# Rounded three-pass products for the gates, branches and output of a hybrid layer, with the attention columns done first

### Which function is being tuned?

```python
h = _rms(x, norm_mix[l]) * (1.0 + sc_m) + sh_m              # 512 x 1024
proj = h @ w_in[l]
q, kv_lat, q_i, k_i, w_i, z, xbc, dt_raw, gate_logits = _split(proj)
...
y_attn = _dsa_attention(q, k, v, q_i, w_i, k_i, rel_bias) @ w_attn_o[l]     # 512 wide -> 1024
y_ssd = _mamba2_ssd(z, xbc, dt_raw, conv_w[l], ...) @ w_ssm_o[l]            # 1024 wide -> 1024
#   _mamba2_ssd ends with: y = y * silu(z); y = y * rsqrt(mean(y*y, per group) + EPS) * norm_w
g_attn, g_ssd = jnp.split(gate_logits, 2, axis=-1)
mixed = jax.nn.sigmoid(g_attn) * y_attn + jax.nn.sigmoid(g_ssd) * y_ssd
x = x + g_m * (mixed @ w_out[l])
h = _rms(x, norm_ffn[l]) * (1.0 + sc_f) + sh_f
x = x + g_f * _moe(h, w_router[l], b_router[l], w_gu[l], b_gu[l], w_dn[l], b_dn[l])
```

### Which lines change?

The 288 products of the stage are made in three rounded passes each (upper x upper, lower x upper, upper x lower). All four blocks of the attention gate and attention branch come first, then the four of the state-space gate and branch. The chunks of `z`, of this stage and of the output use four ring slots, since the other two hold rounded activations; the experts' first loads into these two wait until the output projection is done. Steps of the `z` projection that fill TensorE in the state-space stage are spread 10, 10, 10, 2 over the four token chunks, where they were 8 each. The core of the diff:

```diff
+        for which in range(2):
+            for b in range(4):
+                j = 4 * which + b
+                plan_mix(f"gate{j}", w_in, C_G + 1024 * which + 256 * b)
+                plan_ada(1 + j // 4, 2 * j % DK)
+                plan_mix(f"branch{j}", io["w_ssm_o" if which else "w_attn_o"][0], 256 * b)
+                plan_ada(1 + j // 4, (2 * j + 1) % DK)
...
-            slot = i % RING if i < n_main else (i - n_main) % LATE_RING
+            if i < n_early:
+                slot = i % RING
+            elif i < n_dense or i >= n_main:
+                slot = (i - (n_early if i < n_dense else n_main)) % LATE_RING
...
+                if i in (n_dense + LATE_RING, n_dense + LATE_RING + 1):
+                    sp.wait_ge(S["dense"], DENSE["out"] + DK)
...
+        Z_STEPS = (2, 4, 4)
...
+                if c == 1:
+                    act_h_upper(act)
+            act.wait_ge(S["xend"], TT)
+            act_mix_upper(act, 0)
...
+                if c == TT - 1:
+                    dve_mix_lower(dve, 0)
+                    dve_h_lower(dve)
...
+        def act_mix_upper(act, m):
+            name, first, n = mix_chunks[m]
+            w, arrived = chunk(name)
+            act.wait_ge(*arrived)
+            for i in range(n):
+                old = first + i - 4
+                if old >= 0:
+                    user = max(c for c in range(m) if mix_chunks[c][1] <= old)
+                    act.wait_ge(S["dense"], DENSE["mix"] + 2 * user + 2)
+                act.activation(mix_w_hi[(first + i) % 4], w[:, 4 * i:4 * i + 4, :], ACT.Copy, scale=1.0
+                               ).then_inc(mix_up.sem, 1)
+        def dve_mix_lower(dve, m):
...
+            for i in range(n):
+                dve.wait_ge(*mix_up.at(first + i + 1))
+                dve.tensor_tensor(low[:, 4 * i:4 * i + 4, :], w[:, 4 * i:4 * i + 4, :],
+                                  mix_w_hi[(first + i) % 4].bitcast(F32), ALU.subtract).then_inc(mix_low.sem, 1)
+        def pe_split_dense(pe, m, c, hi, lo, ready=None):
...
+                pe.matmul(bank[:, :], upper, hi[:, k, :], start=k == 0, stop=False)
+                pe.matmul(bank[:, :], low[:, k, cols], hi[:, k, :], start=False, stop=False)
+                ins = pe.matmul(bank[:, :], upper, lo[:, k, :], start=False, stop=k == 4 * n - 1)
...
         def pe_mix(pe):
+            for j in range(8):
+                for i in range(2):
+                    pe_split_dense(pe, 2 * j, i, hT_hi, hT_lo, h_low if j == 0 and i == 0 else None)
+                if j == 4:
+                    pe_modulation(pe, 1, ada)
+                if j == 1:
+                    for g in range(SG):
+                        bank = psum[2 + g]
+                        for i in range(4):
+                            pe_square(pe, SQ["ssd"] + 4 * g + i, ones, bank, start=i == 0, stop=i == 3)
+                for i in range(2):
+                    if j < 4:
+                        pe_split_dense(pe, 2 * j + 1, i, oT_hi, oT_lo, o_low if j == 0 and i == 0 else None)
+                    else:
+                        pe_split_dense(pe, 2 * j + 1, i, yT_hi, yT_lo, y_low if j == 4 and i == 0 else None)
...
         def act_mix(act):
+            for j in range(8):
+                act_mix_upper(act, 2 * j + 1)
...
+                    act.activation(gv[:, i, :], psum[6 + d % 2][:, :], ACT.Sigmoid).then_inc(S["gate"], 1)
+                act_mix_upper(act, 2 * j + 2)
+                if j == 1:
+                    act.wait_ge(S["yz"], DK)
...
+                if j == 2:
+                    for tile in range(DK):
+                        act.wait_ge(S["yT"], tile + 1)
+                        act.activation(yT_hi[:, tile, :], yT[:, tile, :], ACT.Copy, scale=1.0).then_inc(y_up.sem, 1)
...
         def dve_mix(dve):
+            for tile in range(4):
+                dve.wait_ge(*o_up.at(tile + 1))
+                dve.tensor_tensor(oT_lo[:, tile, :], oT[:, tile, :], oT_hi[:, tile, :].bitcast(F32), ALU.subtract
+                                  ).then_inc(o_low.sem, 1)
+            for j in range(8):
+                dve_mix_lower(dve, 2 * j + 1)
+                dve_later_ada(dve, 2 * j)
+                dve_mix_lower(dve, 2 * j + 2)
+                if j == 1:
+                    for g in range(SG):
+                        y = dve_rsqrt(dve, RS["ssd"] + g, SQ["ssd"] + 4 * g + 4, psum[2 + g][:, :], 512, EPS)
...
+                dve_later_ada(dve, 2 * j + 1)
```

More of the change, by code:

```diff
@@ L274, in build, with plan_mix @@
             plan_columns("z", w_in, C_Z + 256 * j, 256, (S["dense"], DENSE["z"] + 2 * j + 2))
[L275 to L279, removed]
+        mix_chunks = []
+        def plan_mix(name, w, lo):
+            n = w.shape[0] // (4 * P)
+            plan_columns(name, w, lo, 256, (S["dense"], DENSE["mix"] + 2 * len(mix_chunks) + 2))
+            first = mix_chunks[-1][1] + mix_chunks[-1][2] if mix_chunks else 0
+            mix_chunks.append((name, first, n))
+        for which in range(2):
[5 more added lines that the diff above has]
+                plan_ada(1 + j // 4, (2 * j + 1) % DK)
         for j in range(4):
-            plan_columns("out", io["w_out"][0], 256 * j, 256, (S["dense"], DENSE["out"] + 2 * j + 2))
+            plan_mix(f"out{j}", io["w_out"][0], 256 * j)
+        n_early, n_dense = first_chunk["z"], len(chunks)
         PLAIN = 1
@@ L332, in build @@
         for i in range(len(chunks)):
-            slot = i % RING if i < n_main else (i - n_main) % LATE_RING
+            if i < n_early:
[3 more added lines that the diff above has]
+            else:
+                slot = (i - n_dense) % RING
+                if slot < LATE_RING:
+                    slot = (slot + n_dense - n_early) % LATE_RING
             slots.append((slot, in_slot[slot][-1] if in_slot[slot] else None, 16 * (len(in_slot[slot]) + 1)))
@@ L1096, in pe_ssd @@
                 pe.matmul(bank[:, 0:SH], after_mask, dA[:, c, :], start=True, stop=True).then_inc(S["dec_mm"], 1)
-                upto(z_steps, 2)
+                upto(z_steps, Z_STEPS[0])
                 pe.wait_ge(S["spread"], c + 1)
@@ L1103, in pe_ssd @@
                                   ).then_inc(S["exp_mm"], 1)
-                upto(z_steps, 3)
+                upto(z_steps, Z_STEPS[1])
                 for q in range(2):
@@ L1124, in pe_ssd @@
                                   start=True, stop=True).then_inc(S["st_mm"], 1)
-                upto(z_steps, 3)
+                upto(z_steps, Z_STEPS[2])
             upto(z_steps)
@@ L1133, in z_done @@
         def z_done(steps):
-            return steps // 4
+            return min(DK, steps // 4)
         def act_z(act, lo, hi):
@@ L1163, in act_ssd @@
                 act.activation(dec, psum[SSD_USE["dec", c, 0]][:, 0:SH], ACT.Exp).then_inc(S["dec"], 1)
-                act_z(act, z_at, z_done(8 * c + 2))
-                z_at = z_done(8 * c + 2)
+                act_z(act, z_at, z_done(sum(Z_STEPS) * c + Z_STEPS[0]))
+                z_at = z_done(sum(Z_STEPS) * c + Z_STEPS[0])
                 if c:
@@ L1174, in act_ssd @@
                                        ACT.Exp).then_inc(S[name], 1)
[L1175 to L1178, removed]
+                act_z(act, z_at, z_done(sum(Z_STEPS) * (c + 1)))
+                z_at = z_done(sum(Z_STEPS) * (c + 1))
+                if c == 1:
+                    act_h_upper(act)
+            act.wait_ge(S["xend"], TT)
+            act_mix_upper(act, 0)
         def dve_ssd(dve):
@@ L1253, in build @@
         ada = xs_tok.rearrange(FLAT)[:, 0:2048]
-        def pe_mix(pe):
[L1256 to L1271, removed]
-                    else:
-                        for i in range(2):
-                            pe_dense(pe, f"mix{blk}{2 * which + 1}", 0, i, lambda k: oT[:, k, :])
+        sb("under_h", [P, LATE_RING, SLOT], where=phase)
@@ new lines, in build, with middle @@
+        rounded_h = sb("rounded_h", [P, DK, T], F32R, where=phase)
+        rounded_branches = sb("rounded_branches", [P, 12 * T], F32R, where=phase)
+        rounded_middle = sb("rounded_middle", [P, chunk_at - 12 * T], F32R, where=phase)
+        rounded_mixed = sb("rounded_mixed", [P, DK, T], F32R, where=phase)
+        phase.close()
+        def middle(at, tiles, n):
+            return rounded_middle[:, at - 12 * T:at - 12 * T + tiles * n].rearrange("p (a b) -> p a b", a=tiles)
+        hT_hi = mixedT_hi = rounded_end.rearrange("p a (b n) -> p (a b) n", n=T)
@@ new lines, in build @@
+        hT_lo = rounded_h
+        oT_lo = rounded_branches[:, 0:4 * T].rearrange("p (a b) -> p a b", a=4)
+        yT_lo = rounded_branches[:, 4 * T:12 * T].rearrange("p (a b) -> p a b", a=DK)
+        mixedT_lo = rounded_mixed
+        yT_hi = middle(chunk_at - DK * T, DK, T)
+        oT_hi = middle(chunk_at - DK * T - 4 * T - 272, 4, T)
+        mix_w_hi = [middle(at, 4, 256) for at in (
+            after_conv + 2 * HALF, after_conv + 3 * HALF, after_conv + 4 * HALF, after_conv - 2 * (T + 8))]
```

(117 more changed lines are left out.)

### Where does the old version spend its time?

One profiled execution on the slowest core, in us unless ns is written; L12 is line 12 of the kernel. 1 busy time (PEld: TensorE's weight loads), 2 busy tenths in 40 slices (PEclk: granted clock), 3 DMA queues, 4 the chain that ended last, 5 costly groups with the idle time before them and its releaser, 6 DMA issues. The chain is left out here.

```text
span 2826.9 us, 28454 instructions
## 1 busy us (share of the span) xinstructions
PE 2588.2 (92%) x10670; PEld 1820.6 (64%) x10670; DVE 1778.5 (63%) x2508; ACT 1330.8 (47%) x1829; POOL 105.2 (4%) x52
## 2 busy tenths in 40 slices
PE   5998779989997999999999999999979999989877
PEld 3443345434455777777777777777758978767656
DVE  5348854431217888888888888888864366536653
ACT  3432232220024667666666666666654442325552
POOL 0000000000001000000000000000140000000000
PEclk8998979989897999999999999999989999999989
DMA  7220000233425999999999999999982332322210
GB/s 237 88 75 30 30 16 23 90 112 134 150 73 198 355 362 359 362 357 361 359 360 362 357 365 352 361 362 354 414 313 75 105 107 88 90 82 75 64 53 33
DMA packets 207904, 575.39 MB, mean 204 GB/s; under 512 B 14824, under 2 KB 126568, under 8 KB 172496
## 3 DMA queue, kind: packets, MB, share of 16 engines
q1 hardware_dynamic: 187504, 516.56, 49.8%
q10 hardware_dynamic: 13344, 31.77, 3.0%
q0 software_dynamic: 6912, 25.17, 2.7%
HBM read 552.99 MB, written 20.47 MB: 203 GB/s over the span
## 5 line engine op out<-in xcount | busy, mean ns | idle before, releaser
L1787 DVE TENSOR_TENSOR rounded_ring<-ring,rounded 128x1024 fp32r<-128x1024 f32 x448 | 522.3, 1220 | 28.2 <-ACT rounded L1781 24.0
L1678 PE MATMUL bank<-rounded 128*128 128x512 f32 x1408 | 456.1, 405 | 2.9 <-ACT rounded L1781 2.9
L1781 ACT ACTIVATE rounded<-ring 128x1024 fp32r<-128x1024 f32 x448 | 439.0, 1062 | 2.3 <-DMA ring<-in_w_dn 1.5
L1680 PE MATMUL bank<-rounded 128*128 128x512 f32 x1408 | 436.9, 392 | 0.0
L1678 PEld LDWEIGHTS bank<-rounded 128*128 128x128 f32 x1408 | 260.6, 189 | 78.6 <-issue 19.3
L1680 PEld LDWEIGHTS bank<-rounded 128*128 128x128 f32 x1408 | 265.6, 189 | 57.3
L1787 DVE TENSOR_TENSOR rounded_end<-work,rounded 128x1024 fp32r<-128x1024 f32 x256 | 296.1, 1218 | 1.8 <-ACT rounded L1781 1.8
L1683 PE MATMUL bank<-rounded_ring,rounded 128*128 128x512 f32 x896 | 277.7, 391 | 4.6 <-DVE rounded_ring L1787 4.6
L139 PE MATMUL bank<-h_hi,w_hi 128*128 128x512 f32 x576 | 238.5, 414 | 28.9 <-DVE y_lo L2893 13.7
L1781 ACT ACTIVATE rounded<-work 128x1024 fp32r<-128x1024 f32 x256 | 250.1, 1059 | 5.7 <-DMA work<-in_w_dn 5.7
L139 PE MATMUL bank<-h_hi,w_lo 128*128 128x512 f32 x576 | 227.1, 394 | 0.0
(11 more groups left out here) (372 smaller groups left out, 3615.1 us busy)
## 6 DMA issues: line engine op xcount, KB each, us to landing
ring<-in_w_gu SPq DMA_DIRECT2D x192, 1024.0 KB, 6.7
work<-in_w_gu SPq DMA_DIRECT2D x64, 1024.0 KB, 5.7
work<-in_w_dn SPq DMA_DIRECT2D x64, 1024.0 KB, 7.0
ring<-in_w_dn SPq DMA_DIRECT2D x64, 1024.0 KB, 6.8
ring<-in_a_w_in SPq DMA_DIRECT2D x24, 1024.0 KB, 5.2
ring<-in_w_ada SPq DMA_DIRECT2D x17, 1024.0 KB, 7.0
expert_rows<-work ACTq DMA_DIRECT2D x31, 512.0 KB, 6.9
ring<-in_w_in SPq DMA_DIRECT2D x15, 1024.0 KB, 5.2
```

The source lines that it names most:

```text
L1678: pe.matmul(bank[:, :], lo, w_hi[:, n * 512:(n + 1) * 512], start=first, stop=False)
L1680: pe.matmul(bank[:, :], hi, w_hi[:, n * 512:(n + 1) * 512], start=False, stop=False)
L1781: act.activation(e_w_hi[h % E_HALVES], w, ACT.Copy).then_inc(S["e_hi"], 1)
L1787: dve.tensor_tensor(w_lo, w, e_w_hi[h % E_HALVES].bitcast(F32), ALU.subtract).then_inc(S["e_lo"], 1)
```

### How fast was the old version?

| what | value |
|---|---|
| median of 3 runs | 2824.93 us |
| profiled execution, its own time | 2828.68 us |
| its span | 2826.9 us |
| mean granted clock of TensorE | 0.952 of full speed |
| TensorE matmul busy | 2588.2 us, 92% |
| VectorE busy | 1778.5 us, 63% |
| ScalarE busy | 1330.8 us, 47% |
| DMA, mean over the span | 204 GB/s |
| TensorE busy, 600 to 750 us (mixing) | 150.0 of 150 us |
| VectorE busy, 600 to 750 us | 39.1 of 150 us |
| ScalarE busy, 600 to 750 us | 8.5 of 150 us |

### Did it help?

Run time stayed within half a per cent, down by 0.49%.

The changed kernel took 2811.79 us (median of 5 runs, 2808.49 to 2813.78) against 2826.69 us (median of 5 runs, 2822.37 to 2828.09) for the kernel before on the same chip: a ratio of 0.9951 with a 95% interval of 0.994 to 0.9963. It is 14.9 us faster. The forecast was 27 us faster.

The account below looks back on a forecast made before the run. The matrix engine was taken to set the pace. 50 us saved - 2 - 9 - 5 - 2.5 - 2 - 6 gave about 24, raised to 27 if the clock holds: 2798 us, range 2780 to 2815.

Parts of the forecast that it names:

- The products: Gates, branches and output: 288 products, each cheaper by 0.175 us in three rounded passes, remove 50 us of matrix work.
- the ring: Four slots, two chunks a step: a gate's load waits for the gate before; 3.5 us per gate, 9 in all.
- the squares: Wait before the first state-space branch, which includes the squares: the same 23 us stays, plus 2 us.
- the second modulation: Wait at the stage's end, forecast as the tail before the output: 2 us.
- The first branch: It waits for twelve activation subtractions and three halves of weights: about 5 us.
- The clock: Matrix engine runs at a lower clock after the new gaps: about 6 us lost, called a guess.
- if the clock holds: Condition for gaining rather more than the summed 24 us; the forecast gain was set at 27 us.
- the experts start earlier by this: After the output: experts start earlier by the whole gain, about 27 us, and their weight stream keeps its length.
- the state-space chunk without filler: The last state-space chunk lacks filler work: 2.5 us lost.
- The strongest rival: All 16 chunks wait 3.5 us for their slots, 56 us in all: 2831 us; no separate chance given.
- The eight-product branches of state space: In the state-space part these branches cover the gates' load delay, so no ring wait was counted there.

### Why the forecast had the direction right and the size nearly double

**The products: right to 2 us.** The forecast took 0.86 us for a plain float32 product and 0.68 us for three rounded passes, 50 us for 288 of them. In the trace after the change 64 products in a row, without a wait and at a granted clock of 1.00, took 44.27 us, 0.692 us each, so that the products are 48 us cheaper. This is the main cause of the measured 14.9 us; the waits, the clock and the start of the experts all got worse. The Trainium skill, page "FP8 and Floating Point Precision", section "TensorE Precision Notes", has true FP32 as four passes through the array. The trace agrees about: 0.858 us for a product and 0.231 us for one rounded pass of the same size, a ratio of 3.7.

**What took the largest part of these 48 us back: the ring.** The change gives each step four loads and the ring four slots, so a gate's weights have the slot of the gate before, and their load is issued in the moment in which that gate is done. To load, round, subtract and free the bank took 9.3 us behind a branch of 5.5 us. TensorE's waits from the first gate to the end of the output grew from 19.2 to 34.5 us, by 15 us. With the same loads in other slots and in the order in which these come free, so that gates alternate between two slots, the waits fell to 19.4 us and the kernel took 2793.09 us, 20.5 us less than the changed kernel beside it (2813.6 us). With the `w_ada` loads left out, and all rounding kept, it took 2793.99 us. So it is the slots, and neither the rounding work nor, within 1 us, the number of bytes.

**How the forecast treated it: near in the sum, off in the places.** It named this mechanism and gave it 9 us, for "two or three" gates of 3.5 us each. The three gates waited 3.9, 3.8 and 3.8 us. But the first of the three isn't the ring's: it kept its 3.9 us with the other slots, since VectorE there normalises the state-space result before it frees the bank. The rest of the ring's cost was before the squares, where the wait of 7.8 us fell to 3.1 us with the other slots, and before the second modulation, 6.7 us against 3.8 us; the forecast had 2 us for each of these places. In both, ScalarE comes to the urgent work only after it has waited for a load and rounded it, and VectorE follows it. The first branch waited 3.2 us, not 5. All its terms for waits add up to 18 us (2 + 9 + 5 + 2), where 15.4 and 15.5 us were measured. So the ring explains why the gain is far from 48 us, but not why it is below the forecast.

**The clock: too small, and then counted on.** The forecast had 6 us for products at the lower clock behind new gaps, a guess, and it raised its own sum from 24 to 27 us "if the clock holds". It did not hold. Take the time from the first gate to the output's end and subtract the waits: 289.2 us before, 247.6 us after, 41.6 us less where 48 were due. So 6.4 us are left for the clock in the shortest execution, and 9.2 us (250.4 us) in a second execution of the same kernel, nearer to the median. The granted clock over the whole stretch fits: 0.93 before, 0.90 and 0.89 after. In the second execution, from 650 to 680 us, TensorE was always busy at a granted clock of 0.83 of full speed, where the first had 0.94.

**The step that failed: "the experts start earlier by this".** That put the loss between the output and the experts at nothing. At the output's end the gain was 25.2 us in the shortest execution, in the forecast's span of 24 to 27, and 20.3 us in the other. At the first rounded expert product it was 20.6 and 15.4 us, and at the end of the span 20.4 and 15.3 us. So 4.6 to 4.9 us got lost between the router and the experts. The two ring slots that hold rounded activations get their expert weights only after the output. These 2 MB left with one more load ahead of the writes of the token rows, which landed in 9.5 us where they took 3.4, and the first gathered rows came 3 us late. With the two loads held until those writes had landed, the writes took 2.9 us and the experts started 2.6 to 2.9 us sooner after the output. That shows what delays the experts' first product. It does not show that the time can be won: at the second block's first product only 0.8 to 1.1 us of it was left, and the whole kernel was 2.2 us faster with overlapping ranges. Another 1.5 us of the loss lies in the first plain float32 products of the experts, which span 6.69 us (before 5.21 us) at a granted clock of 0.51 (before 0.67). The Trainium skill, page "DMA: Bandwidth & Descriptors", section "Issuing engines are not separate DMA queues", says that DMAs of the scalar, sync and gpsimd engines all end up on the same 16 DMA engines and interleave. The trace agrees: ScalarE's writes were slowed by SyncE's loads.

**The sum for an execution near the median** (2811.6 us of span): 48.0 - 15.5 (waits, 34.6 against 19.2) - 9.2 (clock) - 3.1 (the first gate starts at 535.92 instead of 532.86, the state-space chunk without filler, forecast as 2.5; only 1.0 us in the shortest execution) = 20.2 us at the output's end, less 4.9 us to the experts = 15.3 us. The trace shows 15.3 us. Against the forecast of 27, the raise above its own sum (23.5 before rounding) is 3.5 us of the miss, the lost start of the experts 4.9, the clock 3.2, the products 2.0 and the first gate 0.6, and the waits were 2.5 us better than forecast.

**The strongest rival: not borne out.** It had all 16 loads of the stage wait 3.5 us each. The eight-product branches of state space covered the loads, as forecast: from the fifth gate's start to the end of the last branch TensorE did not wait at all.

**Left open.** From the second block's first product on (at 2132.8 us before the change, not at about 2200), three traces took 694.1 to 695.0 us (before, and the two of the changed kernel) and the other three 699.4 to 699.9 us, with the same instructions in it. TensorE's granted clock was 0.96 in the first three and 0.95 in the others. What decides between the two was not tried. These 5 us are more than holding the two loads could gain, so its effect on the whole time stays open too.

### What carries over to other kernels?

When a product gets cheaper, the cover that it gave to a load gets shorter too: for each load, set the time from "slot free" to "product may start" (here 9.3 us) against the work between its slot's last user and itself (5.5 us), also for loads that only another engine waits for in its own queue. Choose slots by who frees them and when, not by counting round: that, with the loads put in the order in which slots come free, was worth 20.5 us here. And look at what was loaded early before and is loaded late now, since it may meet short transfers that the path needs. When such a delay is removed, look at the end of the next stage too: of the 2.6 to 2.9 us won at the experts' start here, about 1 us was left at their end.

### What did the runs show of the hardware that was not expected?

- The clock's lower stretches differ between executions of one kernel. With the same waits before it, to 0.4 us each, a busy window of 30 us had a granted clock of 0.94 in one and 0.83 in the other, and 3 us hung on it.
- TensorE need not be idle for its clock to fall. The first modulation's 16 one-column products followed a gate without a gap, and the first passes behind them start 0.43 us apart instead of 0.23 us, at the lower of the two levels, 1.2 GHz. Before the change, where TensorE had worked without a gap since 591.51 us, the eight products behind the same modulation took 8.65 us (672.58 to 681.23, granted clock 0.80) where eight take 6.87. Timeline of PE after:

```profile
657.50 3.63 PE L538 MATMUL bank<-con,work 128*128 128x1 f32 x32
...
662.22 0.63 PE L1361 MATMUL bank<-rounded_middle,rounded_ring 128*128 128x512 f32 x1
662.65 0.63 PE L1362 MATMUL bank<-rounded_branches,rounded_middle 128*128 128x512 f32 x1
```
